# Second block's attention logits: batches in pairs, with the heads of the two 64-row lanes multiplied in turn

## The chip, the cores and the metric

One NeuronCore of a Trainium2 chip runs the whole program. The metric is the device time in microseconds, the median of several executions; lower is better. The sum of a prediction is made against one profiled execution, whose own time and span stand in the table below.

## The reference

The program is two transformer blocks on 512 tokens of width 1024, in fp32. The first block (two layers of gated differential attention, a pooling mixer and a feed-forward part) is not touched. The second block has three attention branches and a mixture of experts. The change lies in the scores of its branches, of which every head is 64 wide:

```python
def dsa_attention(q, k, v, q_idx, k_idx, w_idx):        # 8 heads, 2 key heads; indexer of 4 heads
        dots = jnp.einsum('bqhd,bsd->bqhs', qi, k_idx_f) * (IDX_DIM ** -0.5)
        score = jnp.einsum('bqhs,bqh->bqs', jax.nn.relu(dots), wi) * (IDX_HEADS ** -0.5)
...
        _, sel = lax.top_k(score, topk)                 # 128 keys of each query
...
        logits = jnp.einsum('bqkgd,bqjkd->bqkgj', qb, ks).astype(jnp.float32) * (dh ** -0.5)
        p = jax.nn.softmax(logits, axis=-1)

def dilated_attention(q, k, v):                         # 3 groups of 8 heads
        for gi, (window, dil) in enumerate(((128, 1), (512, 4), (2048, 16))):
...
            logits = jnp.einsum('bqhd,bqjhd->bqhj', qg, ks).astype(jnp.float32) * (dh ** -0.5)
            lse = jax.nn.logsumexp(logits, axis=-1)
...

def memory_attention(qm, mem_n, w_mem_kv):              # 4 heads, each 128 wide
    logits = jnp.einsum('bshd,bmhd->bhsm', qm, km).astype(jnp.float32) * (M_HEAD_DIM ** -0.5)
```

## The kernel before, in words

All large products are split into parts: ScalarE rounds a unit of weights (128x2048) to `whi`, VectorE computes the rest `wlo`, and each product is three fp32r matmuls on L818, L819 and L820 of 512 columns. The second block goes through a fixed list of slots (`SLOTS2`: ak, ik, mq, then bq, bk, bv of groups 0, 1, 2, then aq, then gates and branches). A slot has two halves of four tiles in banks 0 to 3, and a tile of a half is 12 matmuls. After the sixth and after the twelfth there is a hook, and each hook is one step. Everything small in the second block is placed by its step, on each engine by the same table: an engine works its own list in order and meets the others by semaphores.

The attention works in batches of (query tile i, first head, heads). `BATCHES` has five kinds: m (memory, 8 batches of two 128-row heads, one each 2 steps), d0 (dilation 1, 14 batches, one each step; 2 of four heads with 128 keys, 12 of two heads with 256 keys), d1 and d2 (dilations 4 and 16; 8 batches each of four heads with 128 keys, one each 2 steps), and s (the picked keys, 22 batches, one each 3 steps: 2 of four heads with 128 keys, 4 of two heads with 256, 8 of one head with 384, 8 of one head with 512). For a batch n, `due(kind, at, phase)` gives three moments:

- phase 0: PE's `logits2` (L1156) multiplies queries by keys into a bank, VectorE's `maxima2` (L2351) adds the mask, writes the buffer `p2` and finds the maxima, ScalarE's `exps2` (L1715) exponentiates in place.
- phase 1, two steps later: PE's `turn2` (L1170) transposes the weights into bank 6, ScalarE's `weights2` (L1725) copies them to `pt2`.
- phase 2, three or four steps after the logits: PE's `values2` (L1183) multiplies by the values into bank 7, VectorE's `result2` (L2379, or L2374 for m and s) takes them.

Head h of a 64-wide kind lies on the partitions 0 to 63 for even h and 64 to 127 for odd h, a lane. `heads_by` is 2, so that all heads of a batch are of one lane. In groups 1 and 2 queries and keys are read with a stride of four elements (`dil_cols`). Bank 4 takes the logits of all kinds, and d0 alone uses banks 4 and 5 and both halves of `p2` in turn. Bank 5 also takes the head transposes (`turn_heads`, L1195) and those of the branches' results (`turn_y`, L1210, taken by ScalarE L1747 and VectorE L2460). Before the slot of a branch PE waits until its y is complete (`wait_y`). The indexer's 12 `dots` (L1221; 4 heads of tiles 1 to 3, with 256, 384 and 512 keys) go one to a step into banks 6 and 7 in turn, from step 4 of bk 0 (the middle of its third tile) on; ScalarE's `relu_dots` (one buffer) and VectorE's `score_of` follow each other on each of them.

Of the kernel before, what the change touches and what calls it, by code (L numbers as in the profile page):

```python
# [13 lines left out]
P = 128  # L14
# [20 lines left out]
DH2 = 64  # L35
# [43 lines left out]
for _g in range(3):  # L79
# [5 lines left out]
          ("bv", 2): (1, 1, 1, 1, 0, 0, 0, 0)}  # L85


NEAR = tuple((0, h, 4) for h in (0, 1)) + tuple((i, h, 2) for i in range(1, 4) for h in (0, 4, 1, 5))
FAR = tuple((i, h, 4) for i in range(4) for h in (0, 1))
PICKS = tuple((0, h, 4) for h in (0, 1)) + tuple((1, h, 2) for h in (0, 4, 1, 5)) \  # L90
    + tuple((i, h, 1) for i in (2, 3) for h in range(8))
MEMORY = tuple((i, h, 2) for i in range(4) for h in (0, 2))
BATCHES = {"m": (MEMORY, STEP_FROM["bq", 0], 2), "d0": (NEAR, STEP_FROM["bq", 1], 1), "d1": (FAR, STEP_FROM["bq", 2], 2),
# [10 lines left out]
def due(kind, at, phase):  # L104

    batches, first, every = BATCHES[kind]
    n = at - first - (0, 2, 3 if every == 1 else 4)[phase]
    return n // every if n >= 0 and n % every == 0 and n // every < len(batches) else None


def host_constants():
# [37 lines left out]
def build(nc, A, out):  # L149
    with ExitStack() as ctx:  # L150
# [622 lines left out]
        def span2(kind, i):  # L773

            return {"d0": (max(0, i - 1) * P, min(i + 1, 2) * P), "d1": (i * P, P), "d2": (i * P, P),
                    "s": (0, (i + 1) * P), "m": (0, MEM)}[kind]

        def heads_by(kind):
            return 1 if kind == "m" else 2

        def buffer2(kind, n):

            return n % 2 if kind == "d0" else 0

        def halves_of(name):
            return 1 if name[0] in ("ik", "branch") else 2
# [20 lines left out]
        def _(pe):  # L807
            c = Ledger()

            def take(b):  # L810
                n = c.take(b)
                if n > 1:
                    pe.wait_ge(bank_free[b], n - 1)
                return bank[b]
# [286 lines left out]
            def lane(t, h, j, c0, w):  # L1101
                r = DH2 * (h % 2)
                return t[r:r + DH2, j, c0:c0 + w]
# [27 lines left out]
                for t in range(TOK):  # L1131
                    pe.wait_ge(bank_free[place["head2", name, t][0]], place["head2", name, t][1])

            def logits2(kind, n):
                i, h0, heads = BATCHES[kind][0][n]
                k0, w = span2(kind, i)
                if n == 0:
                    if kind == "m":
                        wait_slot(("mq",))
                        wait_slot("km")  # L1140
                        wait_slot("vm", 2)
                    elif kind == "s":
                        wait_heads(("aq",))
                        wait_heads(("ak",))
                        wait_slot(("ak",))
                    else:
                        wait_heads(("bq", int(kind[1])))
                        wait_heads(("bk", int(kind[1])))
                        wait_slot(("bv", int(kind[1])))
                b = 4 + buffer2(kind, n)  # L1150
                take(b)
                place["logits", kind, n] = (b, c.uses[b])
                batches_begun.n += 1
                place["number", kind, n] = batches_begun.n
                for a in range(heads):
                    last = nc.tensor.matmul(bank[b][:, a * w:a * w + w], queries(kind, h0 + a * heads_by(kind), i),  # L1156
                                            keys2(kind, h0 + a * heads_by(kind), k0, w), start=True, stop=True)
                last.then_inc(bank_full[b], 1)

            def turn2(kind, n):  # L1160
                i, h0, heads = BATCHES[kind][0][n]
# [48 lines left out]
                    last = nc.tensor.transpose(bank[5][:, k * P:k * P + P], src[:, t, k * P:k * P + P], ident[:, :])  # L1210
                last.then_inc(bank_full[5], 1)

            def dots(d):

                i, h = 1 + d // 4, d % 4
                if d == 0:
                    wait_heads(("ik",))
                b = 6 + d % 2
                take(b)
                place["dots", d] = (b, c.uses[b])  # L1220
                nc.tensor.matmul(bank[b][:, 0:(i + 1) * P], lane(iqT, h, h // 2, i * P, P),  # L1221
                                 ik[DH2 * (h % 2):DH2 * (h % 2) + DH2, 0:(i + 1) * P], start=True, stop=True)\
                    .then_inc(bank_full[b], 1)

            def wait_y(b):
                def need(half, j):
# [7 lines left out]
            def second_hooks(name):  # L1234


                def step(half, j, late):
                    at_ = STEP_FROM[name] + 2 * (4 * half + j) + late
                    if late and name == ("ak",) and half == 0 and j < 2:
                        turn_tile(2 * LAYERS, 2 + j, 4)  # L1240
                    if late and heads_turned(name, half, j)[0]:
                        turn_heads(*heads_turned(name, half, j))
                    if late and y_tile(name, half, j) is not None:
                        turn_y(y_tile(name, half, j), j)
                    if at_ in MEMORY_TURNS:
                        turn_y(2, MEMORY_TURNS.index(at_))
                    if 0 <= at_ - DOTS_FROM < 12:
                        dots(at_ - DOTS_FROM)
                    for kind in BATCHES:
                        if due(kind, at_, 2) is not None:  # L1250
                            values2(kind, due(kind, at_, 2))
                        if due(kind, at_, 1) is not None:
                            turn2(kind, due(kind, at_, 1))
                        if due(kind, at_, 0) is not None:
                            logits2(kind, due(kind, at_, 0))
                    if late and name == ("gate", 0, 1) and half == 1:
                        pe.wait_ge(sum_done, j + 1)
                        turn_half(merged, j, 0, 4 + j, ("sum", LAYERS))
                    if late and name == ("wout", 0) and half == 0:
                        pe.wait_ge(sum_done, TOK + j + 1)  # L1260
                        turn_half(merged, j, 1, 4 + j, ("sum", LAYERS))
                    if late and name == ("wout", 1) and half == 1 and j >= 2:
                        turn_tile(2 * LAYERS + 1, j - 2, 4)

                if name == ("ik",):
                    return {}
                return {"middle": lambda half, j: step(half, j, 0), "hook": lambda half, j: step(half, j, 1)}
# [150 lines left out]
        def _(act):  # L1418
# [356 lines left out]
            def second(name, half, j, late):  # L1775

                at_ = STEP_FROM[name] + 2 * (4 * half + j) + late
                if late and name == ("ak",) and half == 0 and j < 2:
                    left_hi_tile(2 * LAYERS, 2 + j)
                if late and heads_turned(name, half, j)[0]:  # L1780
                    heads_of(*heads_turned(name, half, j))
                if late and y_tile(name, half, j) is not None:
                    y_hi_part(y_tile(name, half, j), j)
                if at_ in MEMORY_TURNS:
                    y_hi_part(2, MEMORY_TURNS.index(at_))
                if 0 <= at_ - DOTS_FROM < 12:
                    relu_dots(at_ - DOTS_FROM)
                for kind in BATCHES:
                    if due(kind, at_, 1) is not None:
                        weights2(kind, due(kind, at_, 1))  # L1790
                    if due(kind, at_, 0) is not None:
                        exps2(kind, due(kind, at_, 0))
                if at_ == MERGE_AT:
                    act.wait_ge(shifted, 1)
                    nc.scalar.activation(ast2[:, 4, :], ast2[:, 3, :], ACT.Exp, scale=SCALE2).then_inc(raised, 1)
                if late and name == ("gate", 0, 1) and half == 1:
                    left_hi_half(("sum", LAYERS), j, 0)
                if late and name == ("wout", 0) and half == 0:
                    left_hi_half(("sum", LAYERS), j, 1)
                if late and name == ("wout", 1) and half == 0 and j == 0:  # L1800
                    act.wait_ge(s_route, 16 * 7)
                    nc.scalar.activation(wrboth[:, :, ROUTES:2 * ROUTES], wr[:, :, :], ACT.Copy).then_inc(wr_hi, 1)
                if late and name == ("wout", 1) and half == 1:
                    square(2 * LAYERS + 1, j, (bank_free[j], place["slot", name, j][1]))
                    if j >= 2:
                        left_hi_tile(2 * LAYERS + 1, j - 2)
# [111 lines left out]
        def _(dve):  # L1918
# [414 lines left out]
            def maxima2(kind, n):  # L2333
# [8 lines left out]
                    link(v.tensor_reduce(into_[:, 0, some],  # L2342
                                         bank[b][:, 0:heads * w].rearrange("p (a n) -> p a n", n=w), AX.X, ALU.max))
                else:
                    if kind == "d0" and n >= 2:
                        dve.wait_ge(bank_full[6], place["turned", kind, n - 2][1])
                    mask = {"d0": masks[:, P:2 * P] if i == 0 else masks[:, 0:2 * P], "d1": masks[:, P:2 * P],
                            "d2": masks[:, 2 * P:3 * P],
# [192 lines left out]
            def second(name, half, j, late):  # L2541
# [13 lines left out]
                for kind in BATCHES:  # L2555
                    if due(kind, at_, 2) is not None:
                        result2(kind, due(kind, at_, 2))
                    if due(kind, at_, 0) is not None:
                        maxima2(kind, due(kind, at_, 0))
                if at_ == MERGE_AT:  # L2560
                    merge_groups()
                for _ in range(ROUNDS.get(name, (0,) * 8)[4 * half + j] if late else 0):
# [279 lines left out]
```

## Time and profile before

| what | value |
|---|---|
| median of 3 runs | 2719.46 us (2713.44 to 2719.87) |
| the profiled execution: its time | 2714.44 us |
| its span in the trace | 2712.6 us |
| mean granted TensorE clock | 0.975 |
| PE, VectorE, ScalarE, GpSimd busy | 95%, 55%, 40%, 4% |
| dots | about 1698 to 1728 us |
| d0, d1, d2, s | about 1753 to 1816, 1863 to 1922, 1966 to 2028, 2049 to 2204 us |

PE is TensorE's matmuls and PEld its weight loads. Starts are microseconds from the start of the span. A matmul's record has a latency in it: what a matmul costs the next one is the distance of their starts. The clock is full at 1.0 (2.4 GHz) and half at 0.5 (1.2 GHz).

### The profile page before, as it was taken

What the parts mean: (1) busy time and instruction counts of PE and PEld (TensorE: products, weight loads), DVE (VectorE), ACT (ScalarE), POOL (GpSimd) and SP (SyncE); (2) the same over time, 40 slices, a digit from 0 to 9 for tenths busy, and PEclk for the clock granted to TensorE, in tenths of its full rate; (3) what the DMA queues carried; (4) which work ended last, traced back from release to release, by engine and by line L of the source; (5) the groups of instructions that cost most, each with busy time, mean ns of one, the idle gap of its engine ahead of it and who ended that gap; (6) DMA issues with size and microseconds to landing.
All of it is one profiled execution on the core that took longest, in us unless ns stands there. A gap on an engine that the chain in (4) does not pass through costs nothing.

```text
span 2712.6 us, 32374 instructions
## 1 busy us (share of the span) xinstructions
PE 2581.2 (95%) x12034; PEld 2121.1 (78%) x12034; DVE 1483.1 (55%) x2354; ACT 1084.4 (40%) x1762; POOL 102.8 (4%) x135
## 2 busy tenths in 40 slices
PE   7999999999999999999999999999998999699995
PEld 5777877888878778888888878678886778578884
DVE  5545634444454546653444454557645345679895
ACT  5454323222234554342222234343334323377773
POOL 1000001000000000000000000020000001011111
PEclk9999999999999999999999989999999999899997
DMA  5211353223213112342223222312111223399994
GB/s 171 93 63 55 130 185 99 93 93 104 97 62 109 63 55 90 125 138 98 93 93 103 87 63 66 105 48 78 63 47 51 97 86 103 137 348 403 396 392 180
DMA packets 154503, 336.26 MB, mean 124 GB/s; under 512 B 12578, under 2 KB 59810, under 8 KB 153760
## 3 DMA queue, kind: packets, MB, share of 16 engines
q1 hardware_dynamic: 142496, 287.62, 30.8%
q0 software_dynamic: 9600, 38.85, 4.5%
q10 hardware_dynamic: 2304, 8.39, 0.8%
q8 instruction: 67, 1.10, 0.2%
q14 instruction: 36, 0.29, 0.0%
HBM read 319.03 MB, written 23.10 MB: 126 GB/s over the span
## 4 chain that ended last, share of the span: by engine, by line
PE 85%; DVE 7%; ACT 4%; DMA 2%; issue 2%; POOL 0%; SPq 0%; ACTq 0%; DVEq 0%; POOLq 0%
PE bank L818 25%; PE bank L820 24%; PE bank L819 24%; PE bank L1156 2%; DVE wlo L1935 2%; ACT whi L1422 2%; PE bank L1183 2%; PE bank L976 1%; PE bank L1000 1%; DMA raw<-in_w_out 1%; PE bank L840 1%; PE bank L1170 1%; ACT p L1715 1%; DVE win L2150 1%; PE bank L901 0%
## 5 line engine op out<-in xcount | busy, mean ns | idle before, releaser
L1935 DVE TENSOR_TENSOR wlo<-raw,whi 128x2048 fp32r<-128x2048 f32 (+2 forms) x177 | 399.4, 2259 | 544.0 <-ACT whi L1422 543.6
L818 PE MATMUL bank<-whi,nThi 128*128 128x512 f32 (+1 forms) x1408 | 585.8, 416 | 9.9 <-DVE wlo L1935 9.6
L1422 ACT ACTIVATE whi<-raw 128x2048 fp32r<-128x2048 f32 (+2 forms) x177 | 333.6, 1888 | 608.9 <-PE bank L820 585.1
L820 PE MATMUL bank<-whi,nTlo 128*128 128x512 f32 (+1 forms) x1408 | 556.6, 395 | 0.0
L819 PE MATMUL bank<-wlo,nThi 128*128 128x512 f32 (+1 forms) x1408 | 555.4, 394 | 0.0
L818 PEld LDWEIGHTS bank<-whi,nThi 128*128 128x128 f32 x1408 | 279.6, 199 | 81.0 <-issue 23.7
L818 PE MATMUL bank<-nThi,whi 128*128 128x512 f32 x864 | 341.7, 395 | 1.1 <-DVE nTlo L1963 1.1
L820 PE MATMUL bank<-nThi,wlo 128*128 128x512 f32 x864 | 338.1, 391 | 0.0
L819 PE MATMUL bank<-nTlo,whi 128*128 128x512 f32 x864 | 337.8, 391 | 0.0
L820 PEld LDWEIGHTS bank<-whi,nTlo 128*128 128x128 f32 x1408 | 279.0, 198 | 56.3
L819 PEld LDWEIGHTS bank<-wlo,nThi 128*128 128x128 f32 x1408 | 280.6, 199 | 45.7
L818 PEld LDWEIGHTS bank<-nThi,whi 128*128 128x128 f32 x864 | 163.4, 189 | 35.5 <-issue 1.8
L820 PEld LDWEIGHTS bank<-nThi,wlo 128*128 128x128 f32 x864 | 163.1, 189 | 34.2
L819 PEld LDWEIGHTS bank<-nTlo,whi 128*128 128x128 f32 x864 | 163.5, 189 | 33.4
L818 PE MATMUL bank<-whi,hhi 128*128 128x512 f32 x352 | 139.1, 395 | 11.0 <-issue 11.0
L1993 DVE TENSOR_TENSOR x<-bank,x 128x512 f32<-128x512 f32 x176 | 115.5, 687 | 54.2 <-PE bank L820 53.2
L820 PE MATMUL bank<-whi,hlo 128*128 128x512 f32 x352 | 138.5, 393 | 0.0
L819 PE MATMUL bank<-wlo,hhi 128*128 128x512 f32 x352 | 138.4, 393 | 0.0
L2603 DVE TENSOR_TENSOR wlo<-raw,whi 128x2048 fp32r<-128x2048 f32 x48 | 109.9, 2291 | 31.9 <-ACT whi L1816 31.8
L1816 ACT ACTIVATE whi<-raw 128x2048 fp32r<-128x2048 f32 x48 | 92.0, 1916 | 50.9 <-PE bank L820 50.7
L1979 DVE TENSOR_TENSOR hf<-bank,sg 128x512 f32<-128x512 f32 x44 | 30.4, 692 | 132.3 <-PE bank L820 132.3
L818 PEld LDWEIGHTS bank<-whi,hhi 128*128 128x128 f32 x352 | 67.2, 191 | 25.7 <-issue 11.8
(411 smaller groups left out, 3692.5 us busy)
## 6 DMA issues: line engine op xcount, KB each, us to landing
raw<-in_w_in SPq DMA_DIRECT2D x144, 512.0 KB, 4.6
rawx<-in_w SPq DMA_DIRECT2D x96, 512.0 KB, 7.4
raw<-in_w SPq DMA_DIRECT2D x96, 512.0 KB, 6.6
raw<-in_w_ffn_in SPq DMA_DIRECT2D x88, 512.0 KB, 4.5
raw<-in_w_ffn_out SPq DMA_DIRECT2D x44, 512.0 KB, 4.1
raw<-in_w_out SPq DMA_DIRECT2D x24, 512.0 KB, 4.7
raw<-in_w_gate SPq DMA_DIRECT2D x24, 512.0 KB, 4.4
y_rows<-ysb ACTq DMA_DIRECT2D x16, 512.0 KB, 7.9
```

The costliest lines, as they stand in the source:

```text
L818: nc.tensor.matmul(o, lh, rh, start=first, stop=False)
L819: nc.tensor.matmul(o, lh, rl, start=False, stop=False)
L820: return nc.tensor.matmul(o, ll, rh, start=False, stop=last)
L840: last = nc.tensor.transpose(bank[b][:, k * P:k * P + P], src[:, t, f:f + P], ident[:, :])
L1156: last = nc.tensor.matmul(bank[b][:, a * w:a * w + w], queries(kind, h0 + a * heads_by(kind), i), keys2(kind, h0 + a * heads_by(kind), k0, ...
L1183: last = nc.tensor.matmul(bank[7][:, a * vw:a * vw + vw], pt2[:, a * w + kb * P:a * w + kb * P + P], values_of(kind, h0 + a * heads_by(kin ...
L1422: return nc.scalar.activation(whi[:, s, 0:width], raw[:, s, 0:width], ACT.Copy)
L1816: nc.scalar.activation(parts(STATIC_UNITS, j)[0], raw_of(STATIC_UNITS, j), ACT.Copy).then_inc(hi_done, 1)
L1935: return v.tensor_tensor(wlo[:, s, 0:width], raw[:, s, 0:width], whi[:, s, 0:width].bitcast(F32), ALU.subtract)
L1979: v.tensor_tensor(hf[:, j, :], bank[2 + j][:, :], sg[:, j, :], ALU.mult)\
L1993: v.tensor_tensor(xs, bank[b][:, :], xs, ALU.add).then_inc(bank_free[b], 1)
L2603: v.tensor_tensor(lo, raw_of(STATIC_UNITS, j), hi.bitcast(F32), ALU.subtract).then_inc(split_done, 1)
```

## The change

The logits of two following batches of d0, d1, d2 and s are issued together at the step of the even one: head by head, first one of batch n (in bank 4), then one of batch n+1 (in bank 5). The order of the d0 and s batches with two heads becomes (0, 1, 4, 5), so that each pair has the same query tile and opposite lanes. VectorE and ScalarE take both batches of d1, d2 and s at the even one's step (`shares_due`); for d0 they keep a step each. The turning and the values keep their steps. The second half of `p2` is now used by d1, d2 and s too, with the wait that goes with it. The memory kind stays as it was. The dots go by twos at every second step, both banks taken first; ScalarE and VectorE keep a step for each.

```diff
-NEAR = ... for i in range(1, 4) for h in (0, 4, 1, 5))
+NEAR = ... for i in range(1, 4) for h in (0, 1, 4, 5))
...
+def lanes_due(kind, at):
+    n = due(kind, at, 0)
+    if n is None or kind == "m":
+        return () if n is None else (n,)
+    return () if n % 2 else (n, n + 1)
+
+def shares_due(kind, at):
+    if BATCHES[kind][2] == 1:
+        return () if due(kind, at, 0) is None else (due(kind, at, 0),)
+    return lanes_due(kind, at)
...
         def buffer2(kind, n):
-            return n % 2 if kind == "d0" else 0
+            return 0 if kind == "m" else n % 2
...
-            def logits2(kind, n):
...
-                b = 4 + buffer2(kind, n)
-                take(b)
...
-                for a in range(heads):
-                    last = nc.tensor.matmul(bank[b][:, a * w:a * w + w], ...)
-                last.then_inc(bank_full[b], 1)
+            def logits2(kind, lanes):
...
+                for n in lanes:
+                    b = 4 + buffer2(kind, n)
+                    take(b)
...
+                for a in range(heads):
+                    for n in lanes:
+                        i, h0, _ = BATCHES[kind][0][n]
+                        k0, w = span2(kind, i)
+                        b = 4 + buffer2(kind, n)
+                        ins = nc.tensor.matmul(bank[b][:, a * w:a * w + w], ...)
+                        if a == heads - 1:
+                            ins.then_inc(bank_full[b], 1)
...
-            def dots(d):
+            def dots(first):
...
+                for b in (6, 7):
+                    take(b)
...
+                for d in (first, first + 1):
+                    i, h, b = 1 + d // 4, d % 4, 6 + d % 2
+                    nc.tensor.matmul(bank[b][:, 0:(i + 1) * P], ...).then_inc(bank_full[b], 1)
...
-                    if 0 <= at_ - DOTS_FROM < 12:
+                    if 0 <= at_ - DOTS_FROM < 12 and (at_ - DOTS_FROM) % 2 == 0:
...
-                        if due(kind, at_, 0) is not None:
-                            logits2(kind, due(kind, at_, 0))
+                        if lanes_due(kind, at_):
+                            logits2(kind, lanes_due(kind, at_))
...
-                    if due(kind, at_, 0) is not None:
-                        exps2(kind, due(kind, at_, 0))
+                    for n in shares_due(kind, at_):
+                        exps2(kind, n)
...
-                    if kind == "d0" and n >= 2:
+                    if n >= 2:
                         dve.wait_ge(bank_full[6], place["turned", kind, n - 2][1])
...
-                    if due(kind, at_, 0) is not None:
-                        maxima2(kind, due(kind, at_, 0))
+                    for n in shares_due(kind, at_):
+                        maxima2(kind, n)
```

## Rows read from the trace of the kernel before

**Rows 1.** What PE waited for, 1640 to 2250, then 2066 to 2204: us, times, longest.
```profile
PE bank L1170 <- ACT p L1715: 6.7, 8, 1.9
PE bank L818 <- DVE yTlo L2460: 2.1, 1, 2.1
...
PE bank L1170 <- ACT p L1715: 1.3, 3, 0.7
```

**Rows 2.** Timeline of PE around four transposes in the whole array.
```profile
1818.21 0.39 PE L820 MATMUL bank<-whi,nTlo 128*128 128x512 f32 x1
1818.44 0.60 PE L1195 MATMUL bank<-ident,qt 128*128 128x128 f32 x4
...
1819.11 0.40 PE L819 MATMUL bank<-wlo,nThi 128*128 128x512 f32 x1
```

**Rows 3.** Timeline of PE around 64-row logits: d0's first batch, one of s.
```profile
1752.75 0.39 PE L820 MATMUL bank<-whi,nTlo 128*128 128x512 f32 x1
1753.07 1.16 PE L1156 MATMUL bank<-bk,bq 64*128 64x128 f32 x8
...
1754.49 0.39 PE L819 MATMUL bank<-wlo,nThi 128*128 128x512 f32 x1
...
2152.17 0.40 PE L820 MATMUL bank<-whi,nTlo 128*128 128x512 f32 x1
2152.50 1.12 PE L1156 MATMUL bank<-ak,aq 64*128 64x512 f32 x2
...
2153.89 0.40 PE L819 MATMUL bank<-wlo,nThi 128*128 128x512 f32 x1
```

**Rows 4.** Timeline of PE: d1's first batch, and the first four matmuls of d2's second.
```profile
1862.64 0.39 PE L820 MATMUL bank<-whi,nTlo 128*128 128x512 f32 x1
1862.96 2.23 PE L1156 MATMUL bank<-bk,bq 64*128 64x128 f32 x8
...
1865.45 0.39 PE L819 MATMUL bank<-wlo,nThi 128*128 128x512 f32 x1
...
1973.41 1.30 PE L1156 MATMUL bank<-bk,bq 64*128 64x128 f32 x4
```

**Rows 5.** Weight loads of L1156, 1750 to 2050: duration in ns min/median/max.
```profile
L1156 PEld LDWEIGHTS bank<-bk,bq x192: 182/327/330, 1753.1 to 2016.6; 64*128 64x128 f32 x192
```

**Rows 6.** Timeline of PE and of VectorE between d0's batches 8 and 9.
```profile
1787.40 1.08 PE L1183 MATMUL bank<-bv,pt 128*128 128x64 f32 x8 [1.11 <-DVE O L2379]
...
1784.76 2.29 DVE L1935 TENSOR_TENSOR wlo<-raw,whi 128x2048 fp32r<-128x2048 f32 x1 [2.96 <-ACT whi L1422]
```

**Rows 7.** The chain that ended last, at the start of d0 and of d1.
```profile
1757.69 1.66 ACT p L1715 x8
...
1864.18 2.29 DVE wlo L1935
1867.55 1.66 ACT p L1715 x8
```

**Rows 8.** Timeline of PE: the first turning of d1.
```profile
1869.35 0.63 PE L1170 MATMUL bank<-ident,p 128*128 128x128 f32 x4 [1.21 <-ACT p L1715]
```

**Rows 9.** Timeline of PE, then of VectorE, at the start of s.
```profile
2049.93 1.73 PE L1156 MATMUL bank<-ak,aq 64*128 64x128 f32 x8
...
2057.28 1.16 PE L1156 MATMUL bank<-ak,aq 64*128 64x128 f32 x8
2060.53 0.47 PE L818 MATMUL bank<-whi,yThi 128*128 128x512 f32 x1 [2.09 <-DVE yTlo L2460]
...
2055.53 1.07 DVE L2460 TENSOR_TENSOR yTlo<-bank,yThi 128x512 fp32r<-128x512 f32 x1 [2.69 <-ACT yThi L1747]
2059.33 1.05 DVE L2460 TENSOR_TENSOR yTlo<-bank,yThi 128x512 fp32r<-128x512 f32 x1 [2.14 <-ACT yThi L1747]
```

**Rows 10.** Stretches: span, busy PE, PEld, DVE, ACT, POOL, clock, DMA.
```profile
1897.50:1901.00 3.50, 3.50 (x9) 2.63 (x9) 1.26 (x10) 1.65 (x8) 0.00 (x0) 0.51 0.00 0
...
1966.20:2028.00 61.80, 60.66 (x278) 51.09 (x277) 27.74 (x106) 23.03 (x75) 0.00 (x0) 0.92 0.14 46
```

More of the change, by code:

```diff
@@ L85 @@
           ("bv", 2): (1, 1, 1, 1, 0, 0, 0, 0)}
-NEAR = tuple((0, h, 4) for h in (0, 1)) + tuple((i, h, 2) for i in range(1, 4) for h in (0, 4, 1, 5))
+NEAR = tuple((0, h, 4) for h in (0, 1)) + tuple((i, h, 2) for i in range(1, 4) for h in (0, 1, 4, 5))
 FAR = tuple((i, h, 4) for i in range(4) for h in (0, 1))
-PICKS = tuple((0, h, 4) for h in (0, 1)) + tuple((1, h, 2) for h in (0, 4, 1, 5)) \
+PICKS = tuple((0, h, 4) for h in (0, 1)) + tuple((1, h, 2) for h in (0, 1, 4, 5)) \
     + tuple((i, h, 1) for i in (2, 3) for h in range(8))
@@ L1132, in wait_heads @@
                     pe.wait_ge(bank_free[place["head2", name, t][0]], place["head2", name, t][1])
-            def logits2(kind, n):
-                i, h0, heads = BATCHES[kind][0][n]
-                k0, w = span2(kind, i)
-                if n == 0:
+            def logits2(kind, lanes):
+                if lanes[0] == 0:
                     if kind == "m":
@@ L1149, in logits2 @@
                         wait_slot(("bv", int(kind[1])))
-                b = 4 + buffer2(kind, n)
-                take(b)
-                place["logits", kind, n] = (b, c.uses[b])
-                batches_begun.n += 1
-                place["number", kind, n] = batches_begun.n
-                for a in range(heads):
-                    last = nc.tensor.matmul(bank[b][:, a * w:a * w + w], queries(kind, h0 + a * heads_by(kind), i),
-                                            keys2(kind, h0 + a * heads_by(kind), k0, w), start=True, stop=True)
-                last.then_inc(bank_full[b], 1)
+                for n in lanes:
+                    b = 4 + buffer2(kind, n)
+                    take(b)
+                    place["logits", kind, n] = (b, c.uses[b])
+                    batches_begun.n += 1
+                    place["number", kind, n] = batches_begun.n
+                heads = BATCHES[kind][0][lanes[0]][2]
+                for a in range(heads):
+                    for n in lanes:
+                        i, h0, _ = BATCHES[kind][0][n]
+                        k0, w = span2(kind, i)
+                        b = 4 + buffer2(kind, n)
+                        ins = nc.tensor.matmul(bank[b][:, a * w:a * w + w], queries(kind, h0 + a * heads_by(kind), i),
+                                               keys2(kind, h0 + a * heads_by(kind), k0, w), start=True, stop=True)
+                        if a == heads - 1:
+                            ins.then_inc(bank_full[b], 1)
             def turn2(kind, n):
@@ L1211, in turn_y @@
                 last.then_inc(bank_full[5], 1)
-            def dots(d):
-                i, h = 1 + d // 4, d % 4
-                if d == 0:
+            def dots(first):
+                if first == 0:
                     wait_heads(("ik",))
[L1218 to L1223, printed above, removed]
+                for b in (6, 7):
+                    take(b)
+                    place["dots", first + b - 6] = (b, c.uses[b])
+                for d in (first, first + 1):
+                    i, h, b = 1 + d // 4, d % 4, 6 + d % 2
+                    nc.tensor.matmul(bank[b][:, 0:(i + 1) * P], lane(iqT, h, h // 2, i * P, P),
+                                     ik[DH2 * (h % 2):DH2 * (h % 2) + DH2, 0:(i + 1) * P], start=True, stop=True)\
+                        .then_inc(bank_full[b], 1)
             def wait_y(b):
```

## The prediction

> **What bounds the kernel.** The page comes first: PE is busy 95% of the span, VectorE 55%, ScalarE 40%. The waits of PE over the attention part come next. In 610 us PE lost 6.7 us to the exponentials in eight turnings and 2.1 us to one y [rows 1]; most of the rest of its time there is its own queue. So PE's order of work sets the time, and what a batch of logits costs PE is paid in full, except where PE waits anyway. The third view is the timeline of PE around single batches, from which the prices come, and the fourth the chain at the few places where PE waits.
>
> **Price of an excursion to 64 rows.** I take the time from the start of the last product before a group of small matmuls to the start of the second product after it, and subtract two product steps of 0.23 us. Four transposes of 128 columns in the whole array take 0.90 - 0.46 = 0.44 us, or 0.86 ns a column [rows 2]. Eight passes of 64-row logits with 128 columns, the same two cycles a column, take 1.74 - 0.46 = 1.28 us for 1024 columns; two of 512 columns take 1.72 - 0.46 = 1.26 us [rows 3]. By the column they should take 0.88. So going to 64 rows and back costs 0.39 us each time, whatever the number of matmuls. For strided keys and queries (d1, d2) eight passes take 2.81 - 0.46 = 2.35 us. Four fewer shorten the record from 2.23 to 1.30 us, so that a pass takes 0.233 us, and the excursion 2.35 - 1.86 = 0.49 us [rows 4].
>
> The change halves the excursions: 14, 8, 8, 22 and 12 batches become 7, 4, 4, 11 and 6. I set apart five pairs that meet a wait (below: the first of d0, d1, d2 and s, and d0's 8 and 9). The rest are 5 of d0, 10 of s and 6 of the dots at 0.39 and 3 each of d1 and d2 at 0.49: 21 x 0.39 + 6 x 0.49 = **11.1 us**.
>
> **Price of the passes.** Each fp32 call is two recorded passes (d0, d1 and d2 have 96 calls and 192 matmuls [rows 5]), both in the call's own lane. In the new order the second pass of one call and the first of the next lie in different lanes and banks. No row shows whether they run side by side. From below: not at all, 0. From above: every such neighbour, so that N calls take N+1 passes instead of 2N. Between them stands the weight load. Eight 64-column matmuls of 0.27 us take 1.08 us with their start, 0.11 us each though there are few columns: weights come at one in 0.11 us [rows 6]. The strided load lasts 327 ns against 182 [rows 5], 0.14 more, so that it takes about the 0.233 us of the pass. If loads stay one after the other, two loads fit in a pass of 256 columns (0.22 us) or more, but 128-column passes gain nothing, strided or not. This middle value I take:
> - d0, 5 pairs of 4 calls with 256 columns: 8 passes become 5, 0.66 us each: 3.3.
> - s: 2 such pairs 1.3; 4 pairs of 2 calls with 384 columns, 4 passes become 3, 0.32 each: 1.3; 4 with 512, 0.43 each: 1.7.
> - dots: 2 pairs each of 256, 384 and 512 columns, one pass saved in each: 2 x (0.22 + 0.32 + 0.43) = 1.9.
>
> Together **9.5 us**, between 0 and, with loads side by side too, 9.5 + 6 x 7 x 0.233 = 19.3.
>
> **The five places with a wait.**
> - d0's first pair: the first turning waits for the exponentials, which end at 1759.4 behind a split of weights [rows 7]. That split does not move, both batches lie ahead of the turning, and PE gets there earlier and waits longer. Saved: 0.
> - d0's 8 and 9: PE waits 1.11 us idle for a result that stands behind a split ending at 1787.0 [rows 6]. The cost of batch 9's logits, now ahead of that wait, goes entirely into it: 0.39 + 0.88 = 1.27 saved.
> - d1's first pair: the maxima of batch 0 stand behind a split until 1866.4, the exponentials end about 1869.2 [rows 7], and PE turns at 1869.35 after 1.21 us of idleness [rows 8]. Batch 1's passes move into that idleness: 8 x 0.233 = 1.9 us more before the turning, which comes 0.5 us later since bank 4 is full about 0.4 us after the split's end. Batch 1's own 2.35 us vanish: 1.85 saved. d2's start repeats the pattern: 1.85.
> - s's first pair: here the change costs. PE ran batch 1's logits (2057.28) while it had to wait for the last y anyway, until 2060.53 [rows 9]. Now they stand at step 12, ahead of the y transposes of steps 13 and 15, which need bank 5, and ScalarE has two batches of exponentials ahead of the third y. The maxima of two batches take 2 x 1.0 us after logits that end 0.9 us later (2052.5); exponentials until 2056.9 (1.6 us a batch); the third y then ends in 2.2 us at 2059.1 instead of 2056.6; the fourth follows 3.8 us behind it as before (2056.6 to 2060.4), and the branch starts at 2063.1 instead of 2060.5. The logits that batch 1 no longer adds were covered. Lost: 2.6.
> - s's batches 4, 12 and 20: PE waits at their turnings, 1.3 us idle in all [rows 1], 1.8 us counted from the product before. Longer pairs (one pass more than before: 0.22, 0.32, 0.43) fill 1.0 of it.
>
> Sum: 1.27 + 3.7 - 2.6 + 1.0 = **3.4 us**.
>
> **The clock.** It is half for 3.4 us after 1897.5 and lower in d2 (0.92) than in d1 [rows 10]; before each such stretch PE had a group of values, turning and strided logits of 3.7 us with no product in it. A half-clock stretch costs half of itself, 1.7 us. With unshared strided loads a group that has a pair becomes 1.9 us longer, but there are half as many. I count one stretch more: **-1.7 us**.
>
> **Other edits.** VectorE and ScalarE do the same instructions. At d1, d2 and s they take the second batch earlier, and its buffer waits for a turning that PE issued before these logits, so nothing new stands on PE's path. Taking both banks needs the maxima of the batch before; d0's are written right behind the result for which PE's values wait anyway, 1.0 us against PE's 1.3 us of values and turning. Here 0. For the dots, VectorE and ScalarE alternate over one buffer, 2.3 us against 4.2 us between pairs: 0.
>
> **Sum.** 11.1 + 9.5 + 3.4 - 1.7 = 22.3 us; 2714.4 - 22.3 = 2692. The profiled execution is 5 us under the median of the three runs, so I give 2694 for the median after.
>
> **Rivals.**
> 1. Both loads and passes overlap. Then d1 and d2 gain 6 x 1.63 = 9.8 us, their first pairs 1.0, s's first pair loses 1 less, groups get shorter and the clock gives some 4 us: 38 us, 2676 to 2681. For it: the lanes share no rows. Against it: 64-row passes in one lane show no gain from having half the array. The Trainium skill ("TensorE: Matmul & The Clock Gate", Part 3, "The mechanism") says that matmuls of different row groups run concurrently, with starts about 4 ns apart, and that a load overlaps when the row group differs; by that this rival would hold. No run here shows it yet.
> 2. Passes stay one after another and only excursions are saved. 11.1 + 1.27 + 3.7 - 2.6 + 1.8 (the three waits filled), less two half-clock stretches (3.4): 12 us, 2702 to 2707.
> 3. Slower: changing lanes has a price. The new order changes lanes 108 times (7 + 18 in d0, 56 in d1 and d2, 21 in s, 6 in the dots). The two ends of an excursion cost 0.39 us, 0.2 each. At 0.2 a change, 21.6 us go against the 12 of rival 2: 2724 to 2729. It decides from 0.11 us a change. For it: nothing in the trace shows a neighbour in another lane. Against it: the excursion is paid where the array changes between 128 and 64 rows. The Trainium skill ("TensorEngine Tiling (Array Packing)", "Key Properties") says that a change of tiling mode drains the engine and a change of tile alone doesn't; by that this price would be nothing.
> 4. The start of s runs into a longer chain than counted, or the dots or d0 into VectorE: up to 10 us of the gain go, 2702.
>
> **Chances.** Forecast 0.40, rival 1 0.20, rival 2 0.22, rival 3 0.12, rival 4 0.06. Within 0.3% (8 us) a measurement can't tell it from no change. Faster takes the first three nearly whole: 0.78; the same 0.12; slower 0.10. The range goes from rival 1's lower end to above rival 2: 2675 to 2711.
>
> **What would show it.** In the changed trace the time around a pair of s with 512 columns would be 0.46 + 0.39 + 3 x 0.43 = 2.1 us by the forecast (2.6 by rival 2), around a pair of d1 0.46 + 0.49 + 16 x 0.233 = 4.7 us (3.0 by rival 1); d0's with 256 columns 0.39 + 1.1 (0.39 + 1.76 by rival 2). PE would start the first branch near 2060.5 + 2.6, less what was gained ahead of it. PE's waits at the first turnings of d1 and d2 would be gone. Wrong would be a pair that takes more than its two batches did, or new waits of PE for bank 4 or 5 in d0.

## The result and the profile after

The changed kernel takes 2670.45 us in the median of 4 runs (2667.82 to 2672.5), the kernel before on the same chip 2719.66 us: ratio 0.9822, 95% interval 0.9803 to 0.9842. That is 49 us faster where 25 were forecast, below the lower end of the range (2675). The profiled execution took 2672.38 us with a span of 2670.5, 42.1 us less than the one before. The seven us between the two differences lie in which executions were profiled: before's took 5 us less than the median of its kernel, this one 2 us more.

PE's timeline around the changed groups comes first. In the same order as [rows 3] and [rows 4]: the first pair of d0, a pair of s with 512 columns, the first pair of d1, each from the last product before to the second behind.

```profile
1749.82 0.39 PE L836 MATMUL bank<-whi,nTlo 128*128 128x512 f32 x1
1750.14 1.16 PE L1176 MATMUL bank<-bk,bq 64*128 64x128 f32 x16
...
1751.57 0.39 PE L835 MATMUL bank<-wlo,nThi 128*128 128x512 f32 x1
...
2108.53 0.40 PE L836 MATMUL bank<-whi,nTlo 128*128 128x512 f32 x1
2108.85 1.13 PE L1176 MATMUL bank<-ak,aq 64*128 64x512 f32 x4
...
2110.25 0.40 PE L835 MATMUL bank<-wlo,nThi 128*128 128x512 f32 x1
...
1854.52 0.39 PE L836 MATMUL bank<-whi,nTlo 128*128 128x512 f32 x1
1854.84 2.25 PE L1176 MATMUL bank<-bk,bq 64*128 64x128 f32 x16
1857.02 0.50 PE L834 MATMUL bank<-whi,nThi 128*128 128x512 f32 x1
1857.36 0.40 PE L835 MATMUL bank<-wlo,nThi 128*128 128x512 f32 x1
```

Read the counts and then the distances. A pair has twice the matmuls of a batch before and takes the same time: 1.75 us against 1.74 from product to product, 1.72 against 1.72, 2.84 against 2.81. The second batch of each pair is free on PE, its passes and its excursion. The weight loads of the strided pair show the same: sixteen in the time in which eight were loaded, and each as long as before (median 327 ns, [rows 5]). The first batch of d1 before, then the first pair:

```profile
1862.96 1.94 PEld L1156 LDWEIGHTS bank<-bk,bq 64*128 64x128 f32 x8 [0.36 <-issue]
```
```profile
1854.84 1.96 PEld L1176 LDWEIGHTS bank<-bk,bq 64*128 64x128 f32 x16 [0.36 <-issue]
```

PE's waits in the changed kernel, in the columns of [rows 1]:

```profile
PE bank L1191 <- ACT p L1737: 8.0, 8, 2.3
PE bank L1231 <- DVE yTlo L2482: 4.8, 2, 4.2
PE bank L834 <- DVE yTlo L2482: 3.2, 1, 3.2
PE bank L1204 <- DVE O L2401: 2.5, 2, 1.4
...
PE bank L1243 <- ACT relu L1778: 0.5, 1, 0.5
PE bank L1231 <- DVE asts L2373: 0.5, 1, 0.5
```

The waits for exponentials grew from 6.7 to 8.0 us, with a longest one of 2.3 where it was 1.9; the wait ahead of the first branch grew from 2.1 to 3.2. The last two are new, and so is a second, short wait for a y at the transposes (4.8 us in two where it was 4.2 in one). So a little of the gain turned into waits. The stretches of d1 and d2, and two at half clock, with the columns of [rows 10]:

```profile
1854.50:1902.00 47.50, 46.30 (x276) 39.52 (x275) 34.09 (x116) 22.37 (x75) 0.00 (x0) 1.00 0.17 54
1946.30:1994.50 48.20, 47.07 (x281) 40.20 (x280) 27.41 (x107) 22.70 (x77) 0.00 (x0) 1.00 0.19 62
2026.30:2036.60 10.30, 9.17 (x28) 7.67 (x29) 5.07 (x6) 3.02 (x3) 0.54 (x1) 0.50 0.39 110
1756.80:1760.20 3.40, 3.40 (x14) 2.15 (x13) 0.53 (x3) 1.63 (x7) 0.00 (x0) 0.51 0.36 139
```

d2 ran at 0.92 before and runs at 1.00 now. In exchange d0 has a stretch at half clock behind its first turning, and the first branch one of 10 us, where the trace before has 3.4 us. These two are not fixed features of the changed kernel. It was profiled a second time (the run further down), with no half clock in d0 and 6.8 us at the first branch:

```profile
1752.30:1855.40 103.10, 98.33 (x555) 84.98 (x554) 73.00 (x200) 42.33 (x97) 17.39 (x32) 1.00 0.23 72
2026.80:2033.60 6.80, 5.66 (x17) 4.85 (x18) 4.27 (x5) 2.43 (x2) 0.54 (x1) 0.50 0.13 41
```

d1 and d2 are at full clock in both.

The whole difference of the two profiled executions, from the starts of the same instructions in both timelines:

| from, to | before us | after us | gain | forecast |
|---|---|---|---|---|
| first dot, first logits of d0 | 54.1 | 48.6 | 5.5 | 4.2 |
| to the first of d1 | 109.9 | 104.7 | 5.2 | 6.5 |
| to the first of d2 | 103.6 | 91.8 | 11.8 | 3.3 |
| to the second y transposes (before s) | 79.8 | 65.7 | 14.1 | 3.3 |
| to the first branch's first product | 14.2 | 15.1 | -0.9 | -2.6 |
| to s's last values | 141.6 | 132.5 | 9.1 | 9.2 |

Together 44.8. Ahead of the first dot the profiled execution after is 2.6 us later, behind s it is 0.1 later, neither of which the change touches; 44.8 - 2.7 = 42.1. The forecast's clock term of -1.7 lay in d1 and d2. In the second trace of the changed kernel four of these six stretches agree within 0.1 us; d0 takes 103.1 and the last one 130.4, 1.6 and 2.1 less, as the clock was half for less time in them.

### The profile page after: what moved, and what is told of

The parts are those of the page before. It is cut to its first block, busy times and chain, and to the rows that moved or that the text cites. A ratio compares the mean times of both kernels' runs of the same rounds, so it can differ in the third digit from the quotient of the medians.

```text
span 2670.5 us, 32432 instructions
## 1 busy us (share of the span) xinstructions
PE 2535.0 (95%) x12034; PEld 2093.5 (78%) x12034; DVE 1482.2 (56%) x2354; ACT 1082.7 (41%) x1762; POOL 103.0 (4%) x135
## 4 chain that ended last, share of the span: by engine, by line
PE 85%; DVE 7%; ACT 4%; issue 2%; DMA 2%; SPq 0%; ACTq 0%; POOL 0%; DVEq 0%; POOLq 0%
PE bank L834 25%; PE bank L836 25%; PE bank L835 25%; ACT whi L1444 2%; PE bank L1204 2%; DVE wlo L1957 2%; PE bank L992 1%; PE bank L1176 1%; PE bank L1016 1%; DMA raw<-in_w_out 1%; PE bank L1191 1%; PE bank L856 1%; DMA x<-in_x 1%; ACT p L1737 1%; DVE win L2172 1%
## 5 line engine op out<-in xcount | busy, mean ns | idle before, releaser
L2625 DVE TENSOR_TENSOR wlo<-raw,whi 128x2048 fp32r<-128x2048 f32 x48 | 109.9, 2290 | 31.9 <-ACT whi L1838 31.9
L834 PEld LDWEIGHTS bank<-whi,hhi 128*128 128x128 f32 x352 | 67.1, 191 | 25.7 <-issue 11.8
```

Source lines behind the costliest of these rows:

```text
L834: nc.tensor.matmul(o, lh, rh, start=first, stop=False)
L2625: v.tensor_tensor(lo, raw_of(STATIC_UNITS, j), hi.bitcast(F32), ALU.subtract).then_inc(split_done, 1)
```

## The experiments

Ratios are to the kernel before, run on the same chip. The first four share one set of its runs (median 2719.91), the other four another (2717.93). The line numbers of these kernels are mostly those of the changed one.

**Is it the order of the calls?** The pairs are left, but a batch's calls are no longer mixed with the other's.

```diff
-                for a in range(heads):
-                    for n in lanes:
+                for n in lanes:
+                    for a in range(heads):
```

> The pairs stay, but all calls of batch n are issued before all calls of batch n+1 (single-head pairs and the dots are the same program as in the changed kernel). Theory Q, each lane runs its own passes in order and doesn't wait for the other lane's calls ahead of it: nothing changes, a strided pair of d1 stays at 2.18 us from its first matmul to the next product, the time at 2670 (2666 to 2676). Theory F, matmuls start in the program's order and only neighbours of opposite lanes run side by side: one overlap is left in each pair, d1 and d2 lose 8 x 7 x 0.233 = 13 us, d0 and s about 7, and the longer groups bring half-clock stretches of 1.7 us each, two or three: 2690 to 2697, with 3.9 us for a pair of d1.

Measured: 2679.69 us (2676.37 to 2682.81), ratio 0.9849 (0.9833 to 0.9866). Neither theory: some 9 us slower than the changed kernel (2670.45), less than half of what strict order was to cost (20 to 27 us). The first pair of d1 in its timeline:

```profile
1853.90 3.37 PE L1176 MATMUL bank<-bk,bq 64*128 64x128 f32 x16
1857.20 0.50 PE L834 MATMUL bank<-whi,nThi 128*128 128x512 f32 x1
```

3.30 us to the next product against 2.18 (1854.84 to 1857.02). The difference is 1.12 us, or 4.8 passes of 0.233: of 16 passes 12 to 13 time slots are left, where full overlap has 8 and none 16. The trace doesn't name the lane of a matmul. But a second series of starts begins 1.13 us after the pair, together with the fifth start of the first, and passes of one lane never start that close (0.233 us apart in the next run). So it is the other lane's first pass, the ninth in the program. In d0's pairs of 256 columns, which have only four passes a lane, order made no difference (1.07 us from the first matmul to the next product against 1.06). So a lane's passes can start ahead of their turn while the other lane is busy, but only some four passes ahead.

The reach is not a time. The first pair of d0 has the same sixteen passes, unstrided, in half the time:

```profile
1750.78 1.71 PE L1176 MATMUL bank<-bk,bq 64*128 64x128 f32 x16
1752.42 0.50 PE L834 MATMUL bank<-whi,nThi 128*128 128x512 f32 x1
```

1.64 us against the 1.09 of the changed kernel (1750.14 to 1751.23): 0.55 us, or 4.9 passes of 0.112, and here too the second series begins with the fifth start, after 0.55 us.

**Is it the lanes, or the two banks?** The lists are reordered so that a pair has two batches of one lane.

```diff
-FAR = tuple((i, h, 4) for i in range(4) for h in (0, 1))
+FAR = tuple((i, h, 4) for ii in (0, 2) for h in (0, 1) for i in (ii, ii + 1))
...
+    ... for h in (0, 4, 1, 5) ... for h in (0, 2, 4, 6, 1, 3, 5, 7)
```

> The pairs stay and take two banks in turn, but both batches of a pair are of one lane (d0 and s from their second pair on, d1 and d2 always; the dots stay as changed). Theory L, the lanes' rows make the overlap: every pass is paid again and only the excursions stay halved: d1 and d2 lose 8 x 8 x 0.233 = 15 us, d0 6 x 4 x 0.22 = 5.3, s 2 x 0.88 + 4 x 0.64 + 4 x 0.86 = 7.8, together 28, and half-clock stretches come on top, so 2698 to 2706; a pair of d1 takes 4.1 us to the next product. Theory B, two banks in turn are what brings the overlap: no change, 2670 (2666 to 2676).

Measured: 2703.27 us (2701.37 to 2703.89), ratio 0.9939 (0.9922 to 0.9955), as theory L has it. The first pair of d1, then the stretches of d1 and d2:

```profile
1858.13 4.10 PE L1176 MATMUL bank<-bk,bq 64*128 64x128 f32 x16
1862.16 0.79 PE L834 MATMUL bank<-whi,nThi 128*128 128x512 f32 x1
```
```profile
1857.80:1912.00 54.20, 54.20 (x247) 46.85 (x246) 29.76 (x110) 22.23 (x74) 0.00 (x0) 0.87 0.12 40
1961.60:2018.00 56.40, 56.40 (x267) 48.92 (x266) 26.36 (x98) 22.70 (x75) 0.00 (x0) 0.91 0.12 39
```

The pair takes 4.03 us, every pass paid again (2.18 + 8 x 0.233 = 4.04). Two banks in turn bring nothing without two lanes. What two lanes bring in one bank was not tried. Against the kernel before 17 us are saved, about 5.5 of them in the dots, whose pairs are still of two lanes. The rest can't be set equal to the halved excursions, since the clock took part of them back: from d0 to s 41 us of this trace lie at half clock, 24 us of the one before. The clock fell to 0.87 in d1, where groups of small matmuls are now longest. d2 has three stretches of half clock in both traces and is the fair place. From its first logits to the second y transposes it took 79.8 us before and 76.4 here: 3.4 less, where four excursions of 0.49 are 2.0, and PE's wait at the first turning (1.1) is gone.

**Do the stages add up?** Pairs in d1 and d2 alone, with the other kinds and the dots as before.

```diff
-    if n is None or kind == "m":
+    if n is None or kind not in ("d1", "d2"):
...
-            return 0 if kind == "m" else n % 2
+            return 0 if kind in ("m", "s") else n % 2
...
```

The dots and bank 4 for s are put back too.

> Only d1 and d2 are paired; d0, s and the dots are as in the kernel before. If the stages' gains read from the trace add up (d1 11.8 us and d2 14.1, each with the half-clock stretches that went), it is 26 us faster than before: 2693 (2688 to 2698), and the clock is full through d1 and d2. If the gain of d1 and d2 came mostly from a lucky clock (rival), it is 18 us (8 excursions with the passes of 8 batches, 2.36 us each, are 19): 2700 or more.

Measured: 2690.34 us (2687.31 to 2693.99), ratio 0.9889 (0.9872 to 0.9905). 29.6 us faster than before, with both stretches at full clock:

```profile
1866.80:1914.00 47.20, 46.00 (x275) 39.24 (x275) 33.77 (x116) 22.40 (x75) 0.00 (x0) 1.00 0.17 52
1958.60:2006.50 47.90, 46.77 (x279) 39.90 (x279) 27.33 (x106) 22.45 (x76) 0.00 (x0) 1.00 0.19 59
```

Three fifths of the whole gain come from the two strided groups, where the forecast had seen 7 of 22 us. The full clock came again with half as many groups of small matmuls. It is there in all seven traces whose strided pairs share both lanes' passes from their start on (the changed kernel twice, this run, the next one, and the last three), so it is no accident of one execution. The kernel before has one trace only; that its medians lie 29.6 us from this run's, where the two stretches of the traces give 25.9, speaks for half clock in its other executions too.

**The start of s.** Batches 0 and 1 of s are apart again, the rest stays paired.

```diff
-    if n is None or kind == "m":
+    if n is None or kind == "m" or kind == "s" and n < 2:
...
-            return 0 if kind == "m" else n % 2
+            return 0 if kind == "m" or kind == "s" and n == 1 else n % 2
...
-                        dve.wait_ge(bank_full[6], place["turned", kind, n - 2][1])
+                        dve.wait_ge(bank_full[6], place["turned", kind, n - 1 if kind == "s" and n == 2 else n - 2][1])
```

> As the changed kernel, but s's batches 0 and 1 are apart as before (bank 4 both). Theory C, the pair there makes the y chain longer: the first branch starts again 14.2 us after the second y transpose instead of 15.1, and the half-clock stretch of 10 us behind it shrinks: 1 to 4 us faster than the changed kernel, 2666 to 2669. Rival: the pair costs nothing there and the stretch at half clock comes from the waits for the merge that stay: no difference, 2670, within 0.5.

Measured: 2667.31 us (2662.65 to 2669.26), ratio 0.9802 (0.9786 to 0.9818). The interval overlaps that of the changed kernel, so the times alone decide nothing. The place itself is clear in the traces. The second y transposes and the first branch's start, here:

```profile
2012.90 0.89 PE L1231 MATMUL bank<-ident,O 128*128 128x128 f32 x4 [4.20 <-DVE yTlo L2482]
...
2026.43 0.47 PE L834 MATMUL bank<-whi,yThi 128*128 128x512 f32 x1 [2.10 <-DVE yTlo L2482]
```

and in the changed kernel, with the third y's transposes, which wait for batch 1's maxima, between them:

```profile
2012.34 0.44 PE L1231 MATMUL bank<-ident,O 128*128 128x128 f32 x2 [4.21 <-DVE yTlo L2482]
...
2019.11 0.65 PE L1231 MATMUL bank<-ident,O 128*128 128x128 f32 x4 [0.46 <-DVE asts L2373]
...
2027.43 0.77 PE L834 MATMUL bank<-whi,yThi 128*128 128x512 f32 x1 [3.22 <-DVE yTlo L2482]
```

13.5 us against 15.1, both with 3.4 us at half clock around the second y transposes. The pair at this place costs 1.6 us. The same 1.5 is in the second trace of the changed kernel (15.1) and in the two runs below that keep s's first pair apart (13.6 each). The run with d1 and d2 alone took 15.2 although this pair is apart in it, with 10.2 us at half clock around those transposes; so the place can only be read between traces of equal clock. Behind the first branch's start the half clock lasted 3.4 us here, as in every trace with the pair apart, the one before included; with the pair it was 10.2, 6.8, 6.8, 6.8 and 3.4 us. That the pair's longer wait (3.2 us against 2.1) lengthens this stretch is likely, but not shown.

**The changed kernel again**, beside the last three.

> The changed kernel once more, beside the next ones on the same chip: 2670 (2666 to 2673), ratio 0.982.

Measured: 2668.03 us (2665.57 to 2671.68), ratio 0.982 (0.9803 to 0.9837).

**The first turnings.** On top of the run with s's first pair apart, VectorE takes the maxima of the first batch of d0, d1 and d2 before it splits the next unit of weights.

```diff
...
+            late_split = []
...
                             second(name, half, j, 0)
+                            if late_split:
+                                split_to(late_split.pop())
                             second(name, half, j, 1)
...
-                split_to(c.unit + 3)
+                late_split.append(c.unit + 3)
+                if name not in (("bv", 0), ("bv", 1), ("bv", 2)):
+                    split_to(late_split.pop())
```

> As the run with s's first pair apart; besides, at the starts of d0, d1 and d2 VectorE takes the maxima of the first batch before it splits the next unit of weights, not after. Theory S, the first turnings wait only because the split stands ahead of the maxima in VectorE's order: PE's idleness of 2.5, 1.2 and 1.1 us there goes, 4.5 us faster than with s's first pair apart alone, 2662 (2659 to 2665). Rival: the weights of the split are needed as early as they come, or exponentials stand behind ScalarE's share of the split; PE waits as long as before: no gain, 2667.

Measured: 2660.35 us (2657.64 to 2663.18), ratio 0.979 (0.9773 to 0.9807), and 7.7 us less than the changed kernel in the same set, with no run of the one as slow as any of the other. That holds both edits. VectorE's timeline shows the exchange, PE's waits (1690 to 2250) what it bought:

```profile
1751.62 0.17 DVE L2380 TENSOR_SCALAR ast<-ast 128x4 f32<-128x4 f32 x1
1751.70 2.29 DVE L1957 TENSOR_TENSOR wlo<-raw,whi 128x2048 fp32r<-128x2048 f32 x1
```
```profile
PE bank L1204 <- DVE O L2401: 2.5, 2, 1.4
PE bank L834 <- DVE yTlo L2482: 2.1, 1, 2.1
PE bank L1191 <- ACT p L1737: 1.6, 5, 0.7
PE bank L1176 <- DVE ast L2373: 0.7, 1, 0.7
```

In the repeated changed kernel the third of these was 5.9 us in the same stretch. 4.3 us of it are gone, and 0.7 came back as a wait of the second pair's logits for bank 5, whose maxima now stand behind the split. Theory S holds at these places. Against the second trace of the changed kernel d0, d1 and d2 are 1.4, 1.1 and 1.1 us shorter, 3.5 in all where 4.5 were expected, and the start of the first branch 1.5. The rest of the 7.7 us stands under no edit: 2.9 us between the two traces lie ahead of the first dot, where the programs are the same.

**The other splits** of the attention part, one step later. `SLOT_LATE` is a like list of ten slots for the split at a slot's end.

```diff
+HALF_LATE = (("bq", 1), ("bq", 2), ("aq",), ("gate", 1, 1), ("gate", 2, 0), ("gate", 2, 1))
...
-                        split_to(c.unit + 2)
+                        late_split.append(c.unit + 2)
+                        if name not in HALF_LATE:
+                            split_to(late_split.pop())
...
```

> As the run before it, and from bv 0 to the gates of branch 2 VectorE's other splits go a step later too, behind the results and maxima of the first step of the half. By theory S the remaining waits of PE at turnings and values in d0 and s (1.6, 1.2, 0.9, 0.5 and 0.5 us counted from the product before) go: about 4 us more, 2658. Rival: with a step's work ahead of it the split comes too late for the products, and a wait for weights takes its place: 2662 or more.

Measured: 2661.09 us (2658.41 to 2662.56), ratio 0.9795 (0.9778 to 0.9812): no gain over the run before. PE's waits in its trace:

```profile
PE bank L1207 <- DVE O L2404: 2.5, 2, 1.4
...
PE bank L1194 <- ACT p L1740: 0.3, 2, 0.2
```

The turnings wait 1.3 us less. The line of the values reads as before, but it is not the same two waits. One of d0's (1.42 us) went, and d0 took 1.7 us less; a new one of 1.45 us came in d1, where the result that the values need now stands behind the split, and d1 took 1.7 us more. So the move only carried the wait to another place. No wait for weights took its place, so the rival failed too. The 1.3 us are less than these runs can tell.

**How far ahead?** The lanes change after two calls, four passes.

```diff
-                for a in range(heads):
-                    for n in lanes:
+                for a, n in [(a, n) for g in range(0, heads, 2) for n in lanes
+                             for a in range(g, min(g + 2, heads))]:
```

> As the changed kernel, but the lanes change after two calls (four passes) instead of each call. In the run with batches in sequence the other lane's first pass started together with this lane's fifth, four passes ahead of its turn. If four passes is how far ahead a lane is served (theory W), this order overlaps fully: 2.18 us from a strided pair's first matmul to the next product, 2670. If the reach is a time or a share of a batch (rival), a part of each pair stays unshared: 2.6 to 3.3 us for the pair, 2673 to 2680.

Measured: 2669.9 us (2 runs, 2668.38 and 2671.43), ratio 0.9828 (0.9803 to 0.9853). The first pair of d1:

```profile
1851.52 2.43 PE L1176 MATMUL bank<-bk,bq 64*128 64x128 f32 x16
1853.87 0.50 PE L834 MATMUL bank<-whi,nThi 128*128 128x512 f32 x1
```

2.35 us to the next product, 0.17 more than the full overlap, and far from the 3.30 of the batches in sequence. Both lanes start together here (0.01 us apart). The 0.17 us come in the middle: the other lane's fifth pass starts with this lane's fifth, but its sixth only 0.41 us later, as behind the first pass of a pair, and not 0.233. A reach of about four passes holds, with a small price for each time a lane starts anew. Whether it is counted in passes or in instructions of both kinds was not tried.

## Why the prediction was wrong

- **The bound** was right: PE's order of work sets the time, and VectorE and ScalarE follow. A batch taken off PE came off the time, except at waits.
- **The price of an excursion** was right in size where it can be read alone. A strided pair of one lane took 4.03 us to the next product: sixteen passes of 0.233 and the 0.30 that a batch before had above its eight (2.16 - 1.86). So a group pays once, however many matmuls it has. And d2 with pairs of one lane gained 3.4 us, where the halved excursions and the filled wait give 3.1.
- **The price of the passes** is the step that failed. Its "middle value" was 9.5 us; with the overlap that the traces show, the same pairs and the six of d1 and d2 give 27 (an estimate, at the same prices a pass). Two assumptions made it small. The first was that a call's second pass overlaps only with the first pass of the next call, so that N calls take N+1 passes. Measured: 2N passes take N, since a lane doesn't wait for the passes of the other that stand ahead of it. The second was that loads stay one after the other, so that 128-column passes gain nothing. Measured: sixteen strided loads in the time of eight. With eight passes of 0.233 us shared in each pair, d1 and d2 gave 25.9 us where 6.6 were forecast: eight batches of 2.35 us are 18.8, four half-clock stretches that went 6.8, a wait of values in d1 that went 0.5. Even the upper bound, 19.3, was too low, for it kept the N+1.
- The row that I took for the load's limit (64-column matmuls at 0.11 us each [rows 6]) shows loads in the whole array. It says nothing of loads into two lanes. It was the nearest row, but on the other side of just the border that the change crosses. The Trainium skill ("TensorE: Matmul & The Clock Gate", Part 3, "The mechanism") says that matmuls of different row groups run concurrently, with starts about 4 ns apart, and that a load overlaps when the row group differs. The trace agrees on that: in the first pair of d1 the sixteen starts come in twos, 1 to 14 ns apart, and the pair takes 2.84 us.
- **Rival 1** had the mechanism with a chance of 0.20, at 38 us. With N instead of N+1 each pair has one pass fewer: 1.9 us in the dots, 1.1 in d0, 3.4 in s and 1.9 in d1 and d2, or 46 us in all, between the 42 of the profiled executions and the 49 of the medians. The mechanism is rival 1's; that the total comes so near is partly luck, as the waits and the clock were not as it had them. **Rival 3** (a price for changing lanes) is refuted: 108 changes cost nothing measurable, 1.75 us for a pair with seven of them against 1.74 for a batch with none.
- **The places with a wait, d0 to d2,** held in part. At d0's first pair nothing was saved and the wait grew, from 1.0 to 2.3 us idle. d0 gained 5.2 us in this trace and 6.8 in the second one, where the clock did not fall behind that wait; 6.5 were forecast. That these are near is luck: five pairs with a pass less than counted are 1.1 us more, and the two waits for results, which a pair of unchanged length can't fill, grew by 0.3 each. The waits of d1 and d2 did not go, since the pair was no longer than a batch: their first turnings still wait (1.20 and 1.13 us). Nor were the three waits in s filled, for which 1.0 us had been counted.
- **The start of s.** The chain lengthened as described, but with logits that ended 1.5 us earlier than I had counted (the next product came 4.65 us after the second y transposes): 0.9 because the pair was no longer than a batch, the rest because the clock was half for 3.4 us there and not for 6.8. It lost 0.9 us where 2.6 were forecast.
- **The rest of s** gained 9.1 where 9.2 were forecast, and that is luck too: a pass less in each pair is 3.4 more, the unfilled waits 1.0 less, and 5.7 us more of it at half clock some 2.8 less.
- **The clock** term had the wrong sign. With passes shared the groups got no longer and there were half as many, and the half-clock stretches of d1 and d2 (one and three) are gone. In the runs whose groups are longer (in sequence 0.93 and 0.94, same lane 0.87 and 0.91) they are back. With eight pairs and a pair of 2.2, 3.3 and 4.0 us there are 0, 4 and 7 such stretches: among these kernels the length of the group moves the clock. Why the kernel before had four at a length of 2.2 us, with sixteen groups, is not shown, and a group of other work of the same length was not tried.
- **Other edits at nothing**: nearly so. One pair of dots waited 0.5 us for `relu_dots`, and before it there was no such wait.

## What to carry to other kernels

When 64-row fp32 matmuls of both halves of the array stand within some four passes of each other and write different banks, the second lane was free here, its weight loads and its way to 64 rows and back included; batching for that is worth more than halving the excursions (49 us against the 17 of the pairs of one lane). A resource's price must not be carried over from rows in which it could not be shared: a rate in the whole array is no bound for two lanes. Once a group gets cheap, look at what stands ahead of its consumers in their own queues: moving one weight split behind the first batch's maxima, at three places, gave another 3.5 us.

## What the runs showed of the hardware

- Sixteen 64-row fp32 passes in two lanes took 1.09 us to the next product with 128 columns unstrided and 2.18 us strided, eight passes in one lane 1.08 and 2.16. Four passes of 512 columns took 1.06, two in one lane 1.05.
- How far ahead a lane is served, by the strided pair: with all eight passes of one lane first, 3.30 us; with four in turn, 2.35; with two in turn, 2.18; all in one lane, 4.03. The other lane began with the fifth pass both at 0.233 and at 0.112 us a pass, so the reach goes by passes and not by time.
- Going to 64-row matmuls and back costs 0.39 us (an estimate from [rows 2] and [rows 3]; 0.49 with strided operands, [rows 4]), paid once a group however the lanes stand in it, since a pair of batches took no longer than one.
- Where PE falls to half clock is not fixed by the kernel: of two executions of the changed one, only one had a stretch in d0 (1.6 us of its time), and behind the first branch's start it lasted 10.2 us in one and 6.8 in the other.

The fastest kernel of this study is the one with maxima ahead of the split and s's first pair apart, 2660.35 us against 2717.93 before; the one with the other splits later too, 2661.09, can't be told from it.
